# Second-layer projections of a two-block transformer: five of seven weight chunks as three products of split numbers

**Profiler page.** The page is one execution under the profiler, slowest core; times in us unless marked ns, Lnnn a source line. Parts: engine busy times, 40 slices in busy tenths (PEclk is TensorE's granted clock), DMA queues, the critical chain, the costliest instruction groups (busy, mean ns, idle before and its releaser), DMA issues.

```text
span 1565.6 us, 19696 instructions
## 1 busy us (share of the span) xinstructions
PE 1481.6 (95%) x7621; PEld 1092.2 (70%) x7621; DVE 1010.9 (65%) x1587; ACT 695.9 (44%) x1125; POOL 192.0 (12%) x208
## 2 busy tenths in 40 slices
PE   5999997999999899999999999999999998899999
PEld 2777782554655455788778877878887876768886
DVE  2419747752475854677677768587786556477776
ACT  3311228322211631656146623466666657356654
POOL 1558721000000100200210010000000005000000
PEclk8999999999999989999999999899999999999999
DMA  9585611202484431766686654198884530098882
GB/s 339 193 259 199 223 62 55 82 1 98 145 293 160 165 121 55 234 215 219 189 238 233 224 172 105 55 324 297 311 302 139 188 108 1 1 307 305 292 305 108
DMA packets 186474, 286.55 MB, mean 183 GB/s; under 512 B 13739, under 2 KB 95115, under 8 KB 186380
## 3 DMA queue, kind: packets, MB, share of 16 engines
q1 hardware_dynamic: 172080, 273.56, 50.7%
q0 software_dynamic: 13200, 8.84, 3.0%
q10 hardware_dynamic: 1100, 2.89, 0.5%
HBM read 283.77 MB, written 1.49 MB: 182 GB/s over the span
## 4 chain that ended last, share of the span: by engine, by line
PE 80%; DVE 10%; ACT 5%; DMA 2%; SPq 1%; issue 1%; POOL 0%; DVEq 0%; ACTq 0%; POOLq 0%
PE ps L1309 40%; PE ps L2853 9%; PE ps L2744 3%; PE ps L2871 3%; PE ps L2873 2%; PE ps L2872 2%; DVE acc L2197 2%; DMA ring<-in_w_ada 2%; ACT ps L2045 2%; SPq L421 1%; PE ps L2777 1%; PE ps L2756 1%; PE ps L2765 1%; PE ps L2942 1%; PE ps L2982 1%
## 5 line engine op out<-in xcount | busy, mean ns | idle before, releaser
L1309 PE MATMUL ps<-WB,YP 128*128 128x512 f32 x1196 | 289.5, 396 | 2.7 <-DVE WB L2152 2.7
L1309 PEld LDWEIGHTS ps<-WB,YP 128*128 128x128 f32 x1196 | 228.0, 192 | 51.0 <-issue 2.2
L2152 DVE TENSOR_TENSOR WP<-ring,WP 128x2048 fp32r<-128x2048 f32 (+1 forms) x102 | 219.2, 2164 | 49.0 <-ACT WP L797 48.9
L1309 PE MATMUL ps<-WP,XP 128*128 128x512 f32 x960 | 233.1, 396 | 6.2 <-DVE WP L2152 6.2
L1309 PEld LDWEIGHTS ps<-WP,XP 128*128 128x128 f32 x960 | 178.8, 189 | 44.9 <-DVE XP L2152 4.9
L797 ACT ACTIVATE WP<-ring 128x2048 fp32r<-128x2048 f32 x94 | 179.5, 1914 | 38.2 <-PE ps L1309 38.2
L2152 DVE TENSOR_TENSOR WB<-ring,WB 128x512 fp32r<-128x512 f32 x192 | 128.0, 690 | 85.0 <-ACT WB L651 83.2
L2853 PE MATMUL ps<-ring,XT 128*128 128x512 f32 (+3 forms) x448 | 159.7, 511 | 2.6 <-ACT XT L1988 2.6
L651 ACT ACTIVATE WB<-ring 128x512 fp32r<-128x512 f32 x192 | 114.1, 628 | 53.9 <-PE ps L1309 53.9
L2853 PEld LDWEIGHTS ps<-ring,XT 128*128 128x128 f32 x448 | 81.7, 190 | 71.7 <-issue 63.6
L2197 DVE SCALAR_TENSOR_TENSOR acc<-ring,silu_c,acc 128x512 f32<-128x512 f32 x168 | 126.9, 756 | 4.4
(11 more groups left out here) (406 smaller groups left out, 2190.1 us busy)
## 6 DMA issues: line engine op xcount, KB each, us to landing
ring<-in_w_ada SPq DMA_DIRECT2D x72, 1024.0 KB, 7.4
ring<-in_a_w_in SPq DMA_DIRECT2D x36, 1024.0 KB, 5.0
ring<-in_w_gate SPq DMA_DIRECT2D x64, 512.0 KB, 4.2
ring<-in_w_up SPq DMA_DIRECT2D x64, 512.0 KB, 5.2
ring<-in_w_down SPq DMA_DIRECT2D x32, 1024.0 KB, 6.1
ring<-in_w_in SPq DMA_DIRECT2D x24, 1024.0 KB, 9.5
ring<-in_b_w_in SPq DMA_DIRECT2D x12, 1024.0 KB, 5.0
ring<-in_w_out SPq DMA_DIRECT2D x8, 1024.0 KB, 5.1
```

The source lines that it names most:

```text
L1309: ins = mm(dst, x(a), w(b), start=(start and n == 0), stop=(stop_ and n == 2))
L2152: return v.tensor_tensor(out_, a, b, op)
```

**Old kernel.**

- device time of three runs: 1577.1 us median (1576.3 to 1580.47)
- profiled execution, own time: 1567.37 us
- its span: 1565.6 us
- granted clock of TensorE, mean: 0.974
- TensorE busy: 1481.6 us, 95%
- VectorE busy: 1010.9 us, 65%
- ScalarE busy: 695.9 us, 44%
- GpSimd busy: 192.0 us, 12%

**Task.**

```python
for l in range(2):                                  # first_block
    mod_lat = silu(c) @ w_ada[l] + b_ada[l]
    mod_ctx = silu(c_ctx) @ w_ada[l] + b_ada[l]
    x, ctx = _layer(x, ctx, ...)
# _layer:
xn = rms_norm(x, g_norm) * (1 + sc) + sh
cn = rms_norm(ctx, g_norm) * (1 + sc_c) + sh_c
au, av, az, bq, bk, bv, bz, cq, ck, cv, co, cz, cg = split(xn @ w_in)     # 3344 columns
...                                                 # the same of cn; three branches y_a, y_b, y_c
x = x + gt * (concat(y_a, y_b, y_c) @ w_out)
# second_block, which comes behind:
mod = (silu(c_2) @ w_ada_2[i] + b_ada_2[i]).reshape(b, 6, d)              # 6144 columns a layer
```

**Patch.** Chunks 2 to 6 of the second layer (`SPLIT = 2`) are made in three passes. ScalarE copies the activations' high parts to `XH` and VectorE subtracts their low parts into room of `P` that the context tiles leave free (`XL1`). ScalarE copies the weights' high parts, block by block (`high`), into 14 places (`HIGHS`), most of which are the activations' own room, free once chunk 1 is done. The low parts of even blocks are VectorE's (`low`), those of odd blocks GpSimd's. In each engine's program the parts of chunk k+1 stand in front of what it does for chunk k. Modulation chunks 3 and 4 move into the first layer's output projection (`MODS_OUT`), which now takes the column halves one after the other over all tiles; chunks 5 to 9 stand behind projection chunks 0 to 4.

```diff
-               {0: (('ada2', 0, 3),), 1: (('ada2', 0, 4),), ..., 6: (('ada2', 0, 9),)})
+               {n: (('ada2', 0, 5 + n),) for n in range(5)})
+MODS_OUT = (3, 4)
...
     for n in range(2):
         chunk("wout", 0, n * 512, n * 512 + 512)
+    for c in MODS_OUT:
+        chunk("ada2", 0, c * 512, c * 512 + 512)
     for n, (lo, hi) in enumerate(CHUNKS):
...
+                    if CHUNKS.index(it[2:4]) >= SPLIT:
+                        released.append(("w1_used", 7 * (CHUNKS.index(it[2:4]) - SPLIT) + 4))
+                        continue
...
+        W1H = [WH[:, n] for n in range(4)] + [WX[:, 0:512], WX[:, 512:1024]] + [XL[:, k] for k in range(KB)]
...
         @block.gpsimd
+                for r in range(1, 8 * (len(CHUNKS) - SPLIT), 2) if l == 1 else ():
+                    _, w, hi, lo = win1_block(r)
+                    pool.wait_ge(S("w1_hi"), r + 1)
+                    nc.gpsimd.tensor_tensor(lo, w, hi.bitcast(F32), ALU.subtract).then_inc(S("w1_lo_pool"), 1)
...
         @block.scalar
+                def high(r):
+                    it, w, hi, _ = win1_block(r)
+                    if r % 4 == 0:
+                        item_ready(act, it)
+                    if r == 6:
+                        act.wait_ge(*chunk_projected(SPLIT - 1))
+                        act.wait_ge(S("xt_lo"), 2 * KB)
+                    if r >= HIGHS:
+                        act.wait_ge(*win1_block_used(r - HIGHS))
+                    s_.activation(hi, w, ACT.Copy).then_inc(S("w1_hi"), 1)
                 for k, (lo, hi) in enumerate(CHUNKS):
+                    if l == 1 and SPLIT <= k < 6:
+                        for n in range(8):
+                            high(8 * (k + 1 - SPLIT) + n)
...
         @block.vector
             def out_proj(tiles, side, behind=None):
+                ops = (ada_ops("ada2", 0, ch) for ch in MODS_OUT)
+                for i, (t, n) in enumerate(output_order(tiles)):
+                    if len(tiles) == T:
+                        if i in (0, 5):
+                            chunk_ops = next(ops)
+                        for _ in range(0 if i in (4, 7) else 2 if i < 4 else 4):
+                            next(chunk_ops, None)
...
+                def low(r):
+                    if r % 2:
+                        return
+                    _, w, hi, lo = win1_block(r)
+                    dve.wait_ge(S("w1_hi"), r + 1)
+                    tt(lo, w, hi.bitcast(F32), ALU.subtract).then_inc(S("w1_lo"), 1)
                 for k, (lo, hi) in enumerate(CHUNKS):
+                    if l == 1 and SPLIT <= k < 6:
+                        for n in range(8):
+                            low(8 * (k + 1 - SPLIT) + n)
                     for kind, layer, ch in MODS_BEHIND[l].get(k, ()) if l == 1 else ():
                         ada(kind, layer, ch)
+                    if l == 1 and k == 0:
+                        for n in range(KB):
+                            dve.wait_ge(S("xt_hi"), KB + n + 1)
+                            tt(XL1[n], XT[:, n], XH[:, n].bitcast(F32), ALU.subtract).then_inc(S("xt_lo"), 1)
...
         @block.tensor
+            def project_split_late(n, behind):
+                for k in range(KB):
+                    r = 8 * (n - SPLIT) + k
+                    pe.wait_ge(S("w1_lo"), r // 2 + 1)
+                    pe.wait_ge(S("w1_lo_pool"), (r + 1) // 2)
+                    for (t, (a, e)), u in zip(tiles, us):
+                        mm(b, XH[:, k, cols], hi[:, part], start=(k == 0), stop=False)
+                        mm(b, XH[:, k, cols], lo[:, part], start=False, stop=False)
+                        ins = mm(b, XL1[k][:, cols], hi[:, part], start=False, stop=(k == KB - 1))
...
+                    pe.wait_ge(S("outp_used"), c.at("outp"))
                     norm_by_tile(range(T), before_last=5, before_chunks=3)
```

More of the change, by code:

```diff
@@ L75 @@
 SIDE_CHUNK = (6, 5)
+SPLIT = 2
+HIGHS = 14
 def max_steps(group):
@@ L81, in max_steps, with output_order @@
     return [(t, a) for t in range(2) for a in range(2)] if blocks == 4 else [(None, a) for a in range(2)]
+def output_order(tiles):
+    return [(t, n) for n in range(2) for t in tiles] if len(tiles) == T else [(t, n) for t in tiles for n in range(2)]
 def ring_items():
@@ L2094, in block1 @@
                             evict(P[:, t, rng[0]:rng[1]], lambda b, r=rng: b[:, 0:r[1] - r[0]])
+                        if l == 1 and k == SPLIT - 1 and t >= 2:
+                            for n in range(6) if t == 2 else range(6, 8):
+                                high(n)
                     if k < 6:
@@ L2561, in block1 @@
                     dve.wait_ge(S("evict"), c.up("evict", units))
+                    if l == 1 and k == SPLIT - 1:
+                        low(6)
+                        low(7)
                     if before[1]:
@@ L2879, in project_split @@
                         behind[k // 2]()
+            def project_split_late(n, behind):
+                lo_, hi_ = CHUNKS[n]
+                tiles = [(t, (lo_, hi_) if t >= 2 else CTX_LAST[n]) for t in range(T) if t >= 2 or CTX_LAST[n]]
+                us = [c.up("proj") - 1 for _ in tiles]
+                for k in range(KB):
+                    r = 8 * (n - SPLIT) + k
+                    _, _, hi, lo = win1_block(r)
+                    if n == SPLIT:
+                        pe.wait_ge(S("xt_lo"), KB + k + 1)
+                    pe.wait_ge(S("w1_lo"), r // 2 + 1)
+                    pe.wait_ge(S("w1_lo_pool"), (r + 1) // 2)
+                    for (t, (a, e)), u in zip(tiles, us):
+                        if k == 0:
+                            pe.wait_ge(S("evict"), u - 3)
+                        b, cols, part = bank(u % 4, 0, e - a), slice(128 * t, 128 * t + 128), slice(a - lo_, e - lo_)
+                        mm(b, XH[:, k, cols], hi[:, part], start=(k == 0), stop=False)
+                        mm(b, XH[:, k, cols], lo[:, part], start=False, stop=False)
+                        ins = mm(b, XL1[k][:, cols], hi[:, part], start=False, stop=(k == KB - 1))
+                        if k == KB - 1:
+                            ins.then_inc(S("proj"), 1)
+                    if k < KB - 1:
+                        ins.then_inc(S("w1_used"), 1)
+                    if n == SIDE_CHUNK[1] and k in (1, 3, 5):
+                        behind[k // 2]()
             def from_dve(n=1):
@@ L3111, in block1 @@
                         project_split(k, behind)
-                    for t in range(T) if l == 1 else ():
+                    elif k >= SPLIT:
+                        project_split_late(k, behind)
+                    for t in range(T) if l == 1 and k < SPLIT else ():
                         r = (lo, hi) if (l == 0 or t >= 2) else CTX_LAST[k]
@@ L3115, in block1 @@
                             unit(lambda b: project(b, t, its, r[0] - lo, r[1] - lo, hi - lo))
-                        if k == SIDE_CHUNK[1] and t >= 1:
-                            behind[t - 1]()
                     if l == 0:
@@ L3122, in block1 @@
                             ada_rows(*it[1:])
[L3123 to L3125 removed]
+                    if l == 1 and k - 1 in MODS_BEHIND[1]:
                         ada(1)
```

83 lines of the change are left out of this document (50 added, 33 removed).

**After the run.** Change in run time: +1.0%.

The changed kernel takes 1592.89 us (median of 4 runs, 1590.72 to 1598.46) where the kernel before took 1576.70 beside it: 16.2 us more, ratio 1.0103, 95% interval 1.0071 to 1.0136 (11 to 21 us). Forecast were 1596 and 18.9 us more.

A forecast was written before the change was run, and what follows sets the result against it. TensorE and VectorE were taken to be full at once between 441 and 486 us, so VectorE's chain limits the saving. 1577.1 + 6.7 (waits) + 10.5 (GpSimd slowing VectorE) + 1.7 (clock) gives 1596 us; range 1582 to 1603.

The forecast's parts named there:

- Products: Second layer's chunks 2 to 6 on TensorE: three passes shorten the products, saving 16.7 us.
- Start: First layer's output projection: two modulation groups (1.6 us) and a wait before the transposes (0.2) start chunk 0 1.8 us late.
- VectorE's chain: VectorE from chunk 1's end through normalization to the memset behind post 4: ends at 499.5 instead of 485.9, +13.6 us.
- the disturbance: GpSimd's low parts slow VectorE's operations: 0.88 us each, twelve on the path, 10.5 us, bounds 0 and 15.4.
- The displaced modulation chunk: On VectorE, a modulation chunk now stands behind chunk 3's low parts, delaying the normalization by 6.2 us.
- The wait before chunk 4: TensorE idles 15 us after chunk 3 and modulation, until VectorE makes chunk 4's first low part at 468.0.
- Rival 1: GpSimd does not disturb VectorE in the second layer's stage: 1585.5 us, chance 0.25.
- The clock: TensorE restarts at a lower clock after the second wait, inside chunk 5: +1.7 us, bounds 0 and 3.4.
- The sum: Whole kernel: 6.7 for the two waits, 10.5 for GpSimd's slowing of VectorE, 1.7 for clock: +18.9 us.
- Faster: The products' saving comes through if chunk 4's first low part is done near 453: 1562 us, chance 0.07.
- rival 2: Same as Faster: saving comes through, decided when TensorE ends chunk 3, near 453: 1562 us, chance 0.07.
- Rival 3: No change: chunk 3's weights arrive before 432, modulation keeps its place, 6.7 becomes -1.1: 1576 us, chance 0.08.

The follow-up runs named there:

- the first run of chunks 2 and 6: Kernel before, with only chunks 2 and 6 in three passes and the modulation chunk behind chunk 5 moved between the inserted groups: 1573.70 against 1575.30 us, ratio 0.9980.
- the run with 24 and 11 extra products: The change, plus 24 unread constant products on TensorE before chunk 4 and 11 before chunk 5's first inserted group; ran once, trace only: release 82.2 us.

**Why the prediction was right.**

**Products.** Predicted 10.9 us for a chunk of two units and 16.7 for one with context halves; measured 11.1, and 16.9 at full clock.

**Start.** Predicted 1.8 us for the output projection, measured 1.90. That this is no loss for the whole, since the same groups are missing later, the run of the moves alone shows.

**VectorE's chain.** Predicted 71.8 us from chunk 1's end to the release without the disturbance (427.7 to 499.5), plus 10.5; measured 82.0, of which the run without GpSimd puts 9.4 to the disturbance and so 72.6 to the rest. That 82.3 and 82.0 agree so closely is partly luck. The last weights of chunk 3 were there 14.0 us behind chunk 1's end (ScalarE's copies of 449.14), not 12.6, and without the disturbance the normalization starts 1.8 us later than predicted; four low parts in a row take 2.4 us and not 2.9, twice; and the disturbance on the path was 1.1 smaller. The displaced modulation chunk was put at 6.2 of it; taking it out gave 5.8. The wait before chunk 4 was to be 15 us and up to 20 with the disturbance, and is 21.3, a little more; the one in chunk 5 was to be 9.5 or more and is 10.0.

**The disturbance.** Predicted 0.88 us for each GpSimd low part from the first layer's rows, 10.5 in all, with bounds 0 and 15.4. Measured 0.97 of VectorE's time and 11.6 in all, of which 9.4 on the path, since chunk 3's low parts go at ScalarE's pace. Rival 1 (nothing) falls with the run without GpSimd, where the normalization has its old length. By the page of the Trainium skill cited above (SBUF — State Buffer, Who interferes with whom) a reduction is never held up by GpSimd, and a copy can be; the traces agree: in the run with all low parts on GpSimd, reductions beside it take 0.29 and 0.82 us as ever, while copies of 0.29 us took 1.13 for one beside a GpSimd low part in the first run of chunks 2 and 6. That the mean cost, 0.97 us, is less than GpSimd's whole 1.28 fits this, but what sets that mean is not shown.

**The clock.** The term that was mis-sized: 1.7 us from a stretch at 0.57, measured 2.5, inside its bounds. That the restart before chunk 4 costs nothing was right: at full clock the release came no earlier.

**The sum.** Predicted for the stage 111.7 - 94.6 = 17.1 us (4.9 of the 6.7, 10.5 and 1.7); measured to the scores 17.4. The profiled execution was to take 1586 and took 1594.7, so by itself it missed; 7.3 us of the 8.4 are the stretches with a lower clock set apart above. Carrying over the 9.7 us between the profiled execution and the runs brought the median right, 1592.9 for 1596. It was a guess that held, that the profile of before was a quick one of its kind.

**The rivals.** Faster hung on the first low part of chunk 4 being done when TensorE ends chunk 3, near 453 in the prediction and 461 here: it came at 482.4. But even where that wait is nearly gone, with all low parts on GpSimd, nothing was won. The decisive point was the release behind post 4, not the wait before chunk 4; my rival 2 named too early a point. Rival 3 hung on the weights of chunk 3 arriving some 4 us behind chunk 1's end, so that one modulation chunk kept its place; the first of them were there 11.3 us behind it (ScalarE's copy of 446.43). And with the modulation chunk back in place the loss is still 0.56%.

**What to carry to other kernels.**

Where two engines are full in the same stretch, work taken from one and given to the other can lengthen the stretch, as it did here: count the receiver's chain from its first operation to the event that the giver waits for, and split only the pieces whose helper work falls outside it (here chunks 2 and 6 of seven). Work in program order ahead of a chain displaces all of it, so put what is ready first and what still waits for a transfer last. Taking turns between VectorE and GpSimd saved VectorE no time in this kernel: twelve low parts moved to GpSimd spared its chain 4.8 us and cost it 9.4.

**What the runs showed of the hardware that was not expected.**

The disturbance goes both ways: a GpSimd low part of 1.28 us takes up to 1.9 (3.80 for two at 497.77) beside VectorE's. The fused multiply-add of the modulation, which I had seen only beside an idle GpSimd, is held up as well: seven take 10.84 instead of 5.48 us.

The granted clock went down after a short pause as well: with TensorE busy until 510.0 and again from 512.2 on (the run with 24 and 11 extra products), it was 0.77 in 512 to 514 and 0.50, the 1.2 GHz level, in 514 to 516. Between the two, with no product running, it still showed 1.00 (510 to 512). So the extra products priced the second restart, but in none of the three runs was the time won.
